# An encoder layer's expert stage: fixed blocks with one shared overflow block per four experts, and one-hots built eight at a time

## The chip, the cores and the metric

One Trainium2 chip, one of its cores. The metric is the device time of one execution in microseconds (us); lower is better. The compute engines are TensorE (PE, its weight loads PEld), VectorE (DVE), ScalarE (ACT) and GpSimd (POOL); SyncE (SP) only issues transfers here. All operands are 32-bit floats in HBM.

## The reference

One layer of a hybrid encoder over 1024 tokens of width 1024: an input projection, attention and a state-space branch, a gated merge, then a mixture of experts, an added per-layer embedding, and a final norm. The change touches only the mixture of experts:

```python
scores = jax.nn.sigmoid(jnp.dot(xf, w_router))            # 1024 tokens x 64 experts
biased = scores + router_bias
... # the 4 best of 8 groups of experts, then the 8 best experts of those groups
top_w = take(scores, top_idx) / sum * 2.5
def expert_step(acc, ew):                                 # for each of the 64 experts
    wg, wu, wd, g = ew                                    # 1024x128, 1024x128, 128x1024
    hid = jax.nn.silu(xf @ wg) * (xf @ wu)
    return acc + (hid * g[:, None]) @ wd, None
routed, _ = lax.scan(expert_step, zeros, (w_exp_gate, w_exp_up, w_exp_down, gates))
shared = (jax.nn.silu(xf @ w_sh_gate) * (xf @ w_sh_up)) @ w_sh_down      # width 256
return routed + shared
```

The inputs are drawn from a fixed seed, so the routing is fixed too: 8192 pairs of token and expert. The reference's own selection gives the 64 experts between 87 and 174 tokens each. 30 experts have more than 128 (together 622 tokens over), and seven have more than 160: experts 8, 10, 15, 22, 44, 49 and 55.

## The kernel before, in words

Each engine has its own instruction stream, ordered by semaphores; the order of work is written out by hand. Up to 905 us the projections, attention, merge and output product run (not touched). Then:

**Routing and shared expert** (905 to 1052 us). PE multiplies the router logits; DVE selects 8 experts for each token, and `cnt` and `pos` count the tokens for each expert. Each expert gets as many blocks of 128 slots as its tokens need (at least one), one after the other; a prefix sum over experts gives the first block. For each of 8 token tiles and 8 ranks, 64 pairs in all, a one-hot of the slot (POOL, L451) and a one-hot of the block times the token number (DVE, L1320) are multiplied on PE (L1734) and summed into a table `tab` of slots by blocks: which token lies in which slot. Between these products PE runs the shared expert: four groups of 16 products with the hidden weights (L1755), then for eight token tiles the product back (L1775), which DVE adds to the residual (L1341), and SP stores and reloads those tiles in pairs (L376, L380).

**Expert loop** (1052 to 1691 us). Block t: POOL gathers 128 rows of `hn_rows` by `tab` into one of two buffers (L465; slots without a token are skipped), PE transposes them (`turn_x`, L1789, 8 products), ACT and DVE copy them to SBUF, PE multiplies them with the gate and up weights (`gate_up`, L1801, 8 products of 256 columns), ACT and DVE form the hidden tile, PE transposes it (`turn_h`, L1810) and multiplies it with the down weights (`down`, L1820, 2 products of 512 columns), ACT and DVE copy the result to `yb`, and POOL stores it to `y_rows` (L473). PE's order per block is turn_x(t+1), turn_h(t-1), gate_up(t), down(t-1). PE records every product of 32-bit floats twice, so `gate_up` is 16 records and `down` 4. It reads expert and weight slot of a block from a table in registers.

SP loads the experts' weights (1.5 MB each) into a ring of 4 slots (L405): expert e+4 goes into the slot of e once the last block of e is done (`y_made`), and each issue is followed by a wait for the load before it, so two loads at most are outstanding. SP's and ACT's transfers use one hardware queue each (q1 and q10), POOL's gathers and stores a software queue (q0); all share 16 DMA engines.

**Tail** (1691 to 1875 us): for each token 8 rows of `y_rows` are gathered and summed with their gates, then embedding and final norm.

```python
SLOTS = P        # 128 slots in a block
MAXB = P         # blocks at most
RING = 4
# L1784 on: one block of the loop on PE
    turn_x(t + 1, k, m + 1)
    turn_h(t - 1, k)
    gate_up(t, (1 + k) % 2)
    down(t - 1, k)
```

Of the kernel before, what the change touches and what calls it, by code (L numbers as in the profile page):

```python
# [16 lines left out]
F32 = mybir.dt.float32  # L17
F32R = mybir.dt.float32r
I32 = mybir.dt.int32
# [29 lines left out]
MAXB = P  # L49
AHEAD = 3  # L50
SKIP = 4096
RING = 4
# [55 lines left out]
def build(nc, A, out):  # L108
# [29 lines left out]
    with ctx:  # L138
# [105 lines left out]
        ends = sb("ends", [P, E + 2], I32)  # L244
# [4 lines left out]
        wsg = sb("wsg", [P, NC, 2, SH])  # L249
        wsd = sb("wsd", [P, 2, D])  # L250
# [6 lines left out]
        blk_hot = sb("blk_hot", [P, 4, MAXB])  # L257
        slot_hot = sb("slot_hot", [P, 4, SLOTS])
        top = sb("top", [P, 2, NT, TOPK])
        blk = sb("blk", [P, 4])  # L260
        cnt = sb("cnt", [P, 6, E])

# [11 lines left out]
        h2t = sb("h2t", [P, 4, D])  # L274
        pg = sb("pg", [P, 2, D])
        pT = sb("pT", [P, 2, T])
        yhigh = sb("yhigh", [P, D])
# [5 lines left out]
        ylow = nc.alloc_sbuf_tensor_at("ylow", [P, 2 * TOPK - 4, D], F32, offset=at["wexp"])  # L283
        ypair = [ylow[:, n, :] for n in range(2 * TOPK - 4)] + [lp[:, n, :] for n in range(3)] + [yhigh[:]]
# [10 lines left out]
        def _(sp_):  # L295
# [75 lines left out]
            for e in range(RING):  # L371
                dma(wexp[:, e, :], A["w_exp"][e]).then_inc(S(f"ld_w{e}"), 16)
# [13 lines left out]
            for e in range(RING - 1):  # L386
                sp_.wait_ge(S(f"ld_w{e}"), 16)
                sp_.nop().then_inc(S("w_ready"), 1)
# [5 lines left out]
            for i in range(4):  # L394
                dma(h2t[:, i, :], h2_tiles[i]).then_inc(S(f"ld_e{i}"), 16)
            wpg_parts = wpg[:].rearrange("p c n -> p (c n)").rearrange("p (q n) -> p q n", q=E // RING)
            dma(wpg_parts[:, 0, :], A["w_ple_gate"][0]).then_inc(S("ld_last"), 16)
            with sp_.Fori(1, E // RING) as q:

                dma(wpg_parts[:, bass.ds(q, 1), :].rearrange("p a n -> p (a n)"),  # L400
                    A["w_ple_gate"][bass.ds(q, 1)].rearrange("q p n -> p (q n)")).then_inc(S("ld_last"), 16)
                for r in range(RING):
                    last = sp_.value_load(ends[0:1, bass.ds(RING * q + (r - RING), 1)], min_val=0, max_val=MAXB)
                    sp_.wait_ge(S("y_made"), last + 1)
                    dma(wexp[:, r, :], A["w_exp"][bass.ds(RING * q + r, 1)].rearrange("e p n -> p (e n)"))\  # L405
                        .then_inc(S(f"ld_w{r}"), 16)
                    k = (r - 1) % RING
                    sp_.wait_ge(S(f"ld_w{k}"), 16 * q + (16 if r >= 1 else 0))
                    sp_.nop().then_inc(S("w_ready"), 1)
            for e in range(E - 1, E):  # L410
                sp_.wait_ge(S(f"ld_w{e % RING}"), 16 * (E // RING))
                sp_.nop().then_inc(S("w_ready"), 1)


            out_tiles = out.rearrange("(i p) d -> i p d", p=P)
            for i in range(NT):
                if i + 4 < NT:
                    sp_.wait_ge(S("h3_done"), i + 1)
                    dma(h2t[:, i % 4, :], h2_tiles[i + 4]).then_inc(S(f"ld_e{i % 4}"), 16)
                sp_.wait_ge(S("out_done"), i + 1)  # L420
                dma(out_tiles[i], pg[:, i % 2, :]).then_inc(S(f"st_out{i % 2}"), 16)
# [5 lines left out]
        def _(pool_):  # L427
# [19 lines left out]
            pool_.wait_ge(S("dest_ready"), 1)  # L447
            for n in range(NT * TOPK):
                if n >= 4:
                    pool_.wait_ge(S("hot_used"), n - 3)  # L450
                nc.gpsimd.tensor_scalar(slot_hot[:, n % 4, :], const[:, C_IOTA:C_IOTA + P],  # L451
                                        dst[:, 3, n // TOPK, n % TOPK:n % TOPK + 1], None, ALU.is_equal)\
                    .then_inc(S("slot_hot"), 1)
# [34 lines left out]
            gather(0, 0)  # L488
            gather(1, 1)
            pool_.wait_ge(S("ends_ready"), 1)  # L490
            rounds = pool_.value_load(ends[0:1, E + 1:E + 2], min_val=0, max_val=MAXB // 2 - 2)
            pool_.wait_ge(S("xt_ready"), 1)
            gather(2, 0)
            pool_.wait_ge(S("xt_ready"), 2)
            gather(3, 1)
            for k in range(2):
                pool_.wait_ge(S("xt_ready"), 3 + k)
                gather(4 + k, k)
                store_y(k, k)
            with pool_.Fori(1, pool_.snap(rounds + 1)) as m:  # L500
                for k in range(2):
                    t = 2 * m + (1 + k)
                    pool_.wait_ge(S("xt_ready"), t + 2)
                    gather(t + 3, k)
                    store_y(t - 1, k)
            last = pool_.snap(2 * rounds + 3)
            store_y(last - 1, 0)
            store_y(last, 1)
            pool_.wait_ge(S("gathered0"), 8 * last + 24)
            pool_.wait_ge(S("gathered1"), 8 * last + 24)  # L510
            pool_.wait_ge(S("stored0"), 16 * rounds + 32)
            pool_.wait_ge(S("stored1"), 16 * rounds + 32)
# [1459 lines left out]
```

## Time and profile before

| | |
|---|---|
| median of 3 runs | 1863.03 us (1862.38 to 1865.44) |
| profiled execution | 1876.49 us, its span 1874.7 us |
| mean granted TensorE clock | 0.942 of full |
| PE, PEld, DVE, ACT, POOL busy | 91%, 61%, 43%, 22%, 16% of the span |
| routing and shared expert | 905.7 to 1052.9 us |
| expert loop, 94 blocks | 1052.9 to 1690.9 us |

A line `L1801 PE MATMUL psum<-wexp,xgT` is a group of TensorE records of line 1801 that writes psum from wexp and xgT. Busy time counts overlapping records of an engine once. In timelines the first number is the start, the second the length, both in us; what stands in brackets is idle time ahead and what ended it. The profiled execution is 0.7% longer than the median of the runs.

### The profile page before, as it was taken

How to read it: one execution, taken by the hardware profiler on the slowest of the kernel's cores; microseconds unless marked ns; L12 is line 12 of the kernel's file. 1: busy time of each engine (PE TensorE's matmuls, PEld its weight loads, DVE VectorE, ACT ScalarE, POOL GpSimd, SP SyncE). 2: the span in 40 equal slices, each digit the busy share in tenths (PEclk: the TensorE clock that was granted, in tenths of full speed). 3: DMA queues.
4: the chain of work that ended last, by engine and by line, in shares of the span. 5: the costliest groups of instructions: out<-in, count | busy, mean ns of one | idle time of the engine just before them, and what ended most of it. 6: DMA issues, size and time to landing. Idle time of an engine off the chain costs nothing.

```text
span 1874.7 us, 22054 instructions
## 1 busy us (share of the span) xinstructions
PE 1704.0 (91%) x6645; PEld 1145.6 (61%) x6646; DVE 805.3 (43%) x1354; ACT 417.4 (22%) x748; POOL 298.1 (16%) x432
## 2 busy tenths in 40 slices
PE   6998969999999999899849899999998999992997
PEld 5765734444477777455525567777676777762665
DVE  6479485666531111111583222222222222226785
ACT  3111143333411110111100122222221222223434
POOL 0000010000000000000036122222222222225540
PEclk9999579999999999999879999999999999995999
DMA  5691000000111100232601898778888888857881
GB/s 222 267 399 74 0 0 1 1 5 27 56 51 51 42 33 29 112 112 79 269 1 43 324 338 289 282 271 273 327 284 292 308 275 278 304 195 255 287 288 46
DMA packets 75029, 318.41 MB, mean 170 GB/s; under 512 B 14113, under 2 KB 16481, under 8 KB 65377
## 3 DMA queue, kind: packets, MB, share of 16 engines
q1 hardware_dynamic: 30192, 167.74, 25.7%
q0 software_dynamic: 36576, 116.42, 16.7%
q10 hardware_dynamic: 8208, 33.55, 4.5%
q8 instruction: 33, 0.54, 0.1%
q14 instruction: 20, 0.16, 0.0%
HBM read 233.75 MB, written 99.61 MB: 178 GB/s over the span
## 4 chain that ended last, share of the span: by engine, by line
PE 70%; issue 14%; DVE 7%; DMA 6%; POOL 1%; ACT 1%; SPq 0%; POOLq 0%; DVEq 0%; ACTq 0%
PE psum L1801 17%; PE psum L1820 8%; PE psum L1705 6%; PE psum L1630 6%; PE psum L1668 4%; PE psum L1789 4%; PE psum L1682 3%; PE psum L1684 3%; PE psum L1683 3%; PE psum L1755 3%; PE psum L1616 2%; PE psum L1646 2%; DVE h2t L1423 2%; DMA xg<-hn_rows,idx 2%; PE psum L1647 2%
## 5 line engine op out<-in xcount | busy, mean ns | idle before, releaser
L1801 PE MATMUL psum<-wexp,xgT 128*128 x1504 | 357.2, 392 | 20.4 <-issue 7.6
L1801 PEld LDWEIGHTS psum<-wexp,xgT 128*128 128x128 f32 x1504 | 283.8, 194 | 75.3 <-issue 35.7
L523 ACT ACTIVATE lp<-psum 128x128 f32<-128x128 f32 (+1 forms) x188 | 82.2, 437 | 464.7 <-PE psum L1801 324.8
L1820 PE MATMUL psum<-wexp,lp 128*128 x376 | 176.8, 592 | 1.1 <-DVE lp L1365 1.1
L1358 DVE TENSOR_TENSOR lp<-lp,psum 128x128 f32<-128x128 f32 x94 | 27.1, 288 | 326.3 <-ACT lp L523 326.3
L1630 PE MATMUL psum<-pexp,vaug 128*128 128x512 f32 x256 | 131.9, 596 | 0.0
L1789 PEld LDWEIGHTS psum<-const,xg 128*128 128x128 f32 x752 | 88.3, 142 | 61.4 <-issue 61.2
L1705 PE MATMUL psum<-wout,mergedT 128*128 128x512 f32 x256 | 114.2, 606 | 5.3 <-DMA wout<-in_w_out 5.3
L473 POOL DMA_DIRECT2D y_rows<-lp x94 | 53.6, 570 | 380.0 <-DVE lp L1371 199.9
L1371 DVE COPY lp<-psum 128x512 f32<-128x512 f32 x94 | 65.0, 692 | 110.5 <-PE psum L1820 110.5
L465 POOL DMA_INDIRECT xg<-hn_rows,idx x96 | 98.7, 1028 | 83.2 <-POOL idx L461 83.2
L523 ACT ACTIVATE pexp<-psum 128x512 f32<-128x512 f32 x128 | 76.4, 597 | 157.1 <-PE psum L1647 157.1
L1789 PE MATMUL psum<-const,xg 128*128 128x128 f32 x752 | 98.6, 274 | 11.3 <-DMA xg<-hn_rows,idx 8.2
L784 DVE TENSOR_TENSOR sg<-sg,psum 128x512 f32<-128x512 f32 x32 | 20.6, 684 | 201.5 <-ACT sg L523 201.5
L1682 PE MATMUL psum<-xh,wh 128*128 128x512 f32 x256 | 105.9, 414 | 0.0
L1078 DVE TENSOR_REDUCE smax<-psum 128x1 f32<-128x1024 f32 x64 | 78.0, 1224 | 61.5 <-PE psum L1616 61.5
L1820 PEld LDWEIGHTS psum<-wexp,lp 128*128 128x128 f32 x376 | 71.4, 190 | 51.4 <-issue 46.6
L445 POOL MEMSET tab<- 128x3 f32 x1 | 0.1, 105 | 643.3 <-ACT xnT L523 643.3
L1684 PE MATMUL psum<-xl,wh 128*128 128x512 f32 x256 | 99.9, 390 | 0.0
L1683 PE MATMUL psum<-xh,wl 128*128 128x512 f32 x256 | 99.7, 389 | 0.0
L1705 PEld LDWEIGHTS psum<-wout,mergedT 128*128 128x128 f32 x256 | 49.2, 194 | 65.3 <-issue 65.3
L1646 PE MATMUL psum<-QA,KA 128*128 128x512 f32 x128 | 83.2, 650 | 2.2 <-DMA QB<-smaxT 2.2
(271 smaller groups left out, 2517.2 us busy)
## 6 DMA issues: line engine op xcount, KB each, us to landing
wexp<-in_w_exp SPq DMA_DIRECT2D x64, 1536.0 KB, 8.1
y_rows<-lp POOLq DMA_DIRECT2D x94, 512.0 KB, 7.2
y_rows<-const ACTq DMA_DIRECT2D x1, 32768.0 KB, 89.1
wm<-in_w_merge SPq DMA_DIRECT2D x8, 1408.0 KB, 6.1
htile<-in_x SPq DMA_DIRECT2D x8, 512.0 KB, 3.6
h_rows<-htile SPq DMA_DIRECT2D x8, 512.0 KB, 2.6
hn_rows<-hntile SPq DMA_DIRECT2D x8, 512.0 KB, 2.6
h2t<-h_rows SPq DMA_DIRECT2D x8, 512.0 KB, 9.8
```

The source lines that it names most:

```text
L465: pool_.indirect_dma_start(xg[:, b, :], None, hn_rows, bass.IndirectOffsetOnAxis(idx[:, b:b + 1], 0), bounds_check=T - 1, oob_is_err=False ...
L523: return nc.scalar.activation(out_, in_, func, **kw)
L1078: v.tensor_reduce(smax[:, h, i:i + 1], psum[:, b:b + 2, :].rearrange("p k n -> p (k n)"), AX_X, ALU.max).then_inc(S("max_taken"), 1)
L1630: ins = mm(psum[:, 6 + (2 * h + qh) % 2, :], vaug[:, j, h // REP, at:at + 2 * HD], pexp[:, n % 3, :], start=(j == 0), stop=(j == NT - 1))
L1646: mm(o, KA[:, h // REP, keys], QA[:, h, cols], start=True, stop=False)
L1682: mm(o, w_hi, xh[:, c, cols], start=(c == 0), stop=False)
L1683: mm(o, w_lo, xh[:, c, cols], start=False, stop=False)
L1684: ins = mm(o, w_hi, xl[:, c, cols], start=False, stop=(c == NC - 1))
L1705: ins = mm(psum[:, 2 * (i % 2) + nh, :], mergedT[:, c, P * i:P * i + P], wout[:, c, HALF * nh:HALF * nh + HALF], start=(c == 0), stop=(c = ...
L1789: ins = tr(psum[:, c // 4, P * (c % 4):P * (c % 4) + P], xg[:, b, P * c:P * c + P], ident)
L1801: ins = mm(psum[:, 2 + b, 0:2 * F], xgT[:, b, c, :], wexp[:, bass.ds(slot, 1), 2 * F * c:2 * F * c + 2 * F].rearrange("p a n -> p (a n)"), ...
L1820: ins = mm(psum[:, 5 + nh, :], hidT[:, b, :], wexp[:, bass.ds(slot, 1), at:at + HALF].rearrange("p a n -> p (a n)"), start=True, stop=True)
```

## The change

Every expert now owns one block of 128 slots, whatever its load. Four experts form a team; behind their four blocks comes one side block, in which each of the four owns 32 slots for its tokens 128 to 159. These 64 + 16 = 80 blocks are written out in a fixed order. Tokens from 160 on go to extra blocks behind them, as many as needed, in pairs, at least 4. In a side block `gate_up` and `down` run as four products side by side, each with 32 stationary columns (the expert's own slots) and an own weight slot, and an own quarter of the PSUM partitions.

PE's order is by pairs of blocks: gate_up(t), gate_up(t+1), then turn_h, turn_x of two blocks on, down, for each of the two. The ring has 6 slots. SP issues the loads without waiting for the one before: experts e and its three neighbours, for which `last` is the same side block, become free to load together. Extra blocks use slots 4 and 5 in turn. The gather of block t+4 is issued after turn_x(t+2).

For the table, each token tile builds its eight one-hots of the slot and of the block in one DVE instruction each; ACT multiplies the token number in; they are rounded products (F32R) now. POOL has no part in it. The shared expert's products back stand between them, four ahead of the table's end and four behind. Both changes come with other places in SBUF.

```diff
-MAXB = P
+SIDE = 32
+TEAM = 4
+MAIN = E + E // TEAM
+FULL = SLOTS + SIDE
+MAXB = MAIN + T * TOPK // SLOTS
-RING = 4
+RING = 6
+SPARE = 4
...
-            with sp_.Fori(1, E // RING) as q:
...
-                for r in range(RING):
-                    last = sp_.value_load(ends[0:1, bass.ds(RING * q + (r - RING), 1)], min_val=0, max_val=MAXB)
-                    sp_.wait_ge(S("y_made"), last + 1)
-                    dma(wexp[:, r, :], A["w_exp"][bass.ds(RING * q + r, 1)].rearrange("e p n -> p (e n)"))\
-                        .then_inc(S(f"ld_w{r}"), 16)
-                    k = (r - 1) % RING
-                    sp_.wait_ge(S(f"ld_w{k}"), 16 * q + (16 if r >= 1 else 0))
...
+            for e in range(RING, E):
+                last = (TEAM + 1) * ((e - RING) // TEAM) + TEAM
+                sp_.wait_ge(S("y_made"), last + 1)
+                dma(wexp[:, e % RING, :], A["w_exp"][e]).then_inc(S(f"ld_w{e % RING}"), 16)
...
+            with sp_.Fori(1, rounds) as m:
+                for k in range(2):
+                    sp_.wait_ge(S("y_made"), 2 * m + (MAIN + k - 1))
+                    load_extra(2 * m + k, k)
...
-            for n in range(NT * TOPK):
-                if n >= 4:
-                    pool_.wait_ge(S("hot_used"), n - 3)
-                nc.gpsimd.tensor_scalar(slot_hot[:, n % 4, :], const[:, C_IOTA:C_IOTA + P],
...
+            for t in range(MAIN):
+                pool_.wait_ge(S("xt_ready"), t + 3)
+                gather(t + 4, t % 2)
+                store_y(t, t % 2)
...
+            def scale_blk(i):
+                act.wait_ge(S("blk_one"), i + 1)
+                if i >= 2:
+                    act.wait_ge(S("hot_used"), i - 1)
+                f(blk_hot[:, i % 2], blk_one[:], ACT.Copy, scale=tok1[:, i:i + 1]).then_inc(S("blk_hot"), 1)
...
+                v.tensor_tensor(blk_one[:], bcast(iota[:], 1, TOPK),
+                                bcast(dst[:, 2, i, :], 2, MAXB), ALU.is_equal).then_inc(S("blk_one"), 1)
+                if i >= 2:
+                    dve.wait_ge(S("hot_used"), i - 1)
+                v.tensor_tensor(slot_hot[:, i % 2], bcast(const[:, C_IOTA:C_IOTA + SLOTS], 1, TOPK),
+                                bcast(dst[:, 3, i, :], 2, SLOTS), ALU.is_equal).then_inc(S("slot_hot"), 1)
...
+            block_rows()
+            pairs_of(0)
+            hidden_shared(0)
+            pairs_of(1)
+            hidden_shared(1)
+            pairs_of(2)
+            hidden_shared(2)
+            pairs_of(3)
+            hidden_shared(3)
+            for i in range(4, NT):
+                pairs_of(i)
+                add_shared(i - 4)
...
+            shared_gate_up(1)
+            shared_gate_up(2)
+            fill_slots(0)
+            fill_slots(1)
+            shared_gate_up(3)
+            fill_slots(2)
+            fill_slots(3)
+            pe.wait_ge(S("sh_taken"), 4)
+            for i in range(4):
+                shared_down(i)
+                fill_slots(4 + i)
...
+                n = SLOTS // len(weights)
                 for c in range(NC):
-                    ins = mm(psum[:, 2 + b, 0:2 * F], xgT[:, b, c, :],
-                             wexp[:, bass.ds(slot, 1), 2 * F * c:2 * F * c + 2 * F].rearrange("p a n -> p (a n)"),
-                             start=(c == 0), stop=(c == NC - 1))
+                    for q, slot in enumerate(weights):
+                        own_rows = slice(n * q, n * q + n)
+                        ins = mm(psum[own_rows, 2 + b, 0:2 * F], xgT[:, b, c, own_rows],
+                                 wexp[:, slot, 2 * F * c:2 * F * c + 2 * F], start=(c == 0), stop=(c == NC - 1))
...
+            for t in range(0, MAIN, 2):
+                weights = []
+                for k in range(2):
+                    weights.append(weights_of(t + k))
+                    gate_up(t + k, k, weights[k], t == 0)
+                for k in range(2):
+                    turn_h(t + k, k)
+                    turn_x(t + 2 + k, k, t // 2 + 1)
+                    down(t + k, k, weights[k], t == 0)
```

## Rows read from the trace of the kernel before

**Rows 1.** The page: busy time of TensorE and its weight loads, of the other engines
```profile
PE 1704.0 (91%) x6645; PEld 1145.6 (61%) x6646; DVE 805.3 (43%) x1354; ACT 417.4 (22%) x748; POOL 298.1 (16%) x432
```
**Rows 2.** Two windows of the expert loop: us, PE, PEld, DVE, ACT, POOL, clock, DMA share, GB/s
```profile
1051.00:1115.00 64.00, 57.66 (x248) 43.75 (x249) 14.94 (x32) 11.77 (x24) 15.29 (x26) 0.92 0.93 352
...
1499.00:1563.00 64.00, 62.02 (x284) 46.11 (x283) 18.68 (x40) 14.73 (x30) 17.80 (x30) 1.00 0.81 276
```
**Rows 3.** The stores of line 473: count, ns min/median/max, first and last start
```profile
L473 POOL DMA_DIRECT2D y_rows<-lp x94: 531/570/583, 1068.1 to 1690.8; - x94
```
**Rows 4.** Timeline of TensorE over one block of the loop
```profile
1112.40 3.72 PE L1801 MATMUL psum<-wexp,xgT 128*128 x16
1115.95 1.88 PE L1820 MATMUL psum<-wexp,lp 128*128 x4
1117.67 1.04 PE L1789 MATMUL psum<-const,xg 128*128 128x128 f32 x8
1118.55 0.27 PE L1810 MATMUL psum<-const,lp 128*128 128x128 f32 x1
1118.82 1.56 PE L1801 MATMUL psum<-wexp,xgT 128*128 x6
```
**Rows 5.** Timeline of TensorE early in the span: products on tiles of 64 and 32 columns
```profile
105.50 3.71 PE L1548 MATMUL psum<-Ug,wsu 128*64 128x128 f32 x64 [0.78 <-ACT wsu L523]
...
85.74 0.31 PE L1523 MATMUL psum<-cblk,bbz 128*32 128x32 f32 x4
85.98 0.41 PE L1524 MATMUL psum<-cblk,vp 128*128 128x32 f32 x2
86.23 0.61 PE L1526 MATMUL psum<-cblk,vp 128*128 128x32 f32 x4
86.67 0.28 PE L1520 MATMUL psum<-cblk,vp 128*128 128x32 f32 x1
```
**Rows 6.** All weight loads of line 405
```profile
DMA to landing us min/median/max: 7.1/8.0/11.2
```
**Rows 7.** The weight loads of line 405 issued in 1090 to 1120 us
```profile
L405 SPq DMA_DIRECT2D wexp<-in_w_exp x5: 333/333/337, 1091.9 to 1118.0; - x5
```
**Rows 8.** The gathers of line 465 issued in the same 1090 to 1120 us
```profile
DMA to landing us min/median/max: 7.1/7.2/8.1
```
**Rows 9.** The gathers of line 465 issued in 1425 to 1440 us
```profile
DMA to landing us min/median/max: 6.7/9.3/10.8
```
**Rows 10.** Timeline around one late gather
```profile
1436.51 3.72 PE L1801 MATMUL psum<-wexp,xgT 128*128 x16 [0.30 <-issue]
...
1445.43 1.07 PE L1789 MATMUL psum<-const,xg 128*128 128x128 f32 x8 [3.49 <-DMA xg<-hn_rows,idx]
...
1447.68 6.42 PE L1801 MATMUL psum<-wexp,xgT 128*128 x16 [0.97 <-DVE xgT L1352]
...
1456.72 3.72 PE L1801 MATMUL psum<-wexp,xgT 128*128 x16
```
**Rows 11.** Windows over routing and shared expert, columns as in rows 2
```profile
942.00:967.00 25.00, 0.01 (x1) 0.00 (x0) 23.72 (x40) 0.00 (x0) 0.68 (x1) 0.55 0.00 0
967.00:1019.00 52.00, 50.50 (x207) 30.46 (x207) 24.21 (x83) 1.79 (x3) 40.17 (x65) 0.95 0.00 1
```
**Rows 12.** Groups of instructions in 900 to 1060 us
```profile
L451 POOL TENSOR_SCALAR slot_hot<-const,dst 128x128 f32<-128x128 f32 x64 | 40.8, 644 | 67.8 <-DVEq L1276 59.3 <-PE psum L1734 7.6
L1775 PE MATMUL psum<-wsd,shT 128*128 128x512 f32 x64 | 27.7, 594 | 1.6 <-DVEq L1335 1.6
L1264 DVE TENSOR_REDUCE dst<-oh 128x8 f32<-128x512 f32 x16 | 11.0, 686 | 0.5
L1341 DVE TENSOR_TENSOR h1t<-h1t,psum 128x1024 f32<-128x1024 f32 x4 | 4.9, 1221 | 10.6 <-PE psum L1775 10.6
```
**Rows 13.** Timeline: the last wait for the residual, and the loop's first product
```profile
1044.90 1.22 DVE L1341 TENSOR_TENSOR h1u<-h1u,psum 128x1024 f32<-128x1024 f32 x1 [3.49 <-DMA h1u<-h_rows]
...
1052.88 0.71 PE L1801 MATMUL psum<-wexp,xgT 128*128 x1
```

More of the change, by code:

```diff
@@ L261, in build @@
         cnt = sb("cnt", [P, 6, E])
+        iota = sb("iota", [P, MAXB])
+        place = sb("place", [P, 4, E])
         shT = sb("shT", [P, 2, T])
@@ L370, in _ @@
                 dma(h1p[k][:], h1_pairs[k]).then_inc(S(f"ld_g{k}"), 16)
-            for e in range(RING):
+            for e in range(SPARE):
                 dma(wexp[:, e, :], A["w_exp"][e]).then_inc(S(f"ld_w{e}"), 16)
@@ L753, in square_of @@
                 own.wait()
-                own.add(f(junk, h2t[:, i % 4, :], ACT.Square, accum_out=stat[:, 0, i:i + 1]))
+                own.add(f(junk, h2t[i % 4], ACT.Square, accum_out=stat[:, 0, i:i + 1]))
                 own.wait()
@@ L1226, in _ @@
                                                in1=rt[:, SEL, i, :], op0=ALU.add, op1=ALU.mult))
+            numbers = const[:, C_IOTA:C_IOTA + P]
+            TEAM_NO, AT_MAIN, TO_SIDE, TO_EXTRA = range(4)
+            own.add(v.tensor_copy(iota[:, 0:P], numbers))
+            tsc(iota[:, P:MAXB], numbers[:, 0:MAXB - P], float(P), ALU.add)
+            tsc(place[:, TEAM_NO], numbers[:, 0:E], 1.0 / TEAM, ALU.mult, -(TEAM - 1) / (2 * TEAM), ALU.add)
+            own.wait()
+            tsc(place[:, TEAM_NO], place[:, TEAM_NO], ROUND, ALU.add)
@@ L1790, in turn_x, with gate_up @@
                 ins.then_inc(S("xt_ready"), 1)
-            def gate_up(t, b, early=False):
-                expert = pe.value_load(rows[0:1, bass.ds(t, 1)], min_val=0, max_val=E - 1)
-                slot = pe.value_load(rows[1:2, bass.ds(t, 1)], min_val=0, max_val=RING - 1)
-                pe.wait_ge(S("w_ready"), expert + 1)
+            def gate_up(t, b, weights, early=False):
                 pe.wait_ge(S("xa"), t + 1)
@@ L1823, in down, with weights_of @@
                 ins.then_inc(S("y_made"), 1)
-            pe.nop().then_inc(S("y_made"), 1)
+            def weights_of(t):
+                team, n = t // (TEAM + 1), t % (TEAM + 1)
+                experts = [TEAM * team + n] if n < TEAM else [TEAM * team + k for k in range(TEAM)]
+                for e in experts[-1:]:
+                    pe.wait_ge(S(f"ld_w{e % RING}"), 16 * (e // RING + 1))
+                return [e % RING for e in experts]
+            loads = [len(range(SPARE + k, E, RING)) for k in range(2)]
@@ new lines, in _ @@
+            pe.wait_ge(S("ends_ready"), 1)
+            rounds = pe.value_load(ends[0:1, 0:1], min_val=2, max_val=(MAXB - MAIN) // 2)
+            with pe.Fori(1, rounds) as m:
+                t = 2 * m + (MAIN - 2)
+                for k in range(2):
+                    pe.wait_ge(S(f"ld_w{SPARE + k}"), 16 * m + 16 * loads[k])
+                    gate_up(t + k, k, [SPARE + k])
+                for k in range(2):
+                    turn_h(t + k, k)
+                    turn_x(t + 2 + k, k, m + MAIN // 2)
+                    down(t + k, k, [SPARE + k])
@@ L1852, in _ @@
+            first = pe.snap(2 * rounds + (MAIN - 2))
+            for k in range(2):
+                pe.wait_ge(S(f"ld_w{SPARE + k}"), 16 * rounds + 16 * loads[k])
+                gate_up(first + k, k, [SPARE + k])
+            for k in range(2):
+                turn_h(first + k, k)
+                down(first + k, k, [SPARE + k])
+            pe.wait_ge(S("ld_last"), 16 * (2 * NC + 4))
             for k in range(4):
```

459 lines of the change are left out of this document (225 added, 234 removed).

## The prediction

> **What bounds the kernel now.** I read first the page's busy times, then the windows over the expert loop and a timeline of one of its blocks, then the transfers, and last the windows over the routing. TensorE is busy for 91% of the span, the others for less than half [rows 1]. In an undisturbed part of the loop it is busy for 62.0 of 64 us at full clock, beside a DMA share of 0.81 [rows 2]: the loop is TensorE's. One block is 3.55 us of gate and up products, 1.72 of down, 0.88 of input transposes and 0.27 of the hidden one, 6.42 us from gate_up to gate_up [rows 4]. The loop has 94 blocks, as many as there are stores [rows 3], and runs from 1052.88 [rows 13] to the last store at 1690.8 [rows 3]: 638 us, 6.79 a block. What lies above 6.42 is mostly a few late gathers. At 1445 PE waits 3.49 us for one; the step takes 1447.68 - 1436.51 = 11.17 us, and the next, its first product at a lower clock, 9.04 [rows 10]: 7.4 us lost. That was where weight loads follow each other closely; gathers took up to 10.8 us there [rows 9].
>
> The routing is different. From 942 to 967 PE does nothing while DVE is busy 23.7 of 25 us; then for 52 us PE alternates between shared products and the table's small ones, with POOL busy for 40 [rows 11] at 0.644 us a one-hot [rows 12].
>
> **The blocks.** The reference's routing gives 94 blocks of 128 before, and the trace has them. After: 64 own blocks, 16 side blocks, and one extra block for each of the seven experts above 160 tokens, rounded to pairs: 8. In all 88. In a row at 6.42 that is 6 x 6.42 = 39 us less.
>
> **A block's length.** The same products are in a common block; register reads for expert and slot go, and two gate_ups follow each other. I take 6.35 us (6.42 if nothing is gained; 6.2 if the hidden transpose hides). A team of five blocks is 31.8 us.
>
> **The side block** decides. Its gate_up has 8 x 4 products with 32 stationary columns, 64 records in place of 16, its down 16 in place of 4. One after the other they would each stream all columns: 4 x (3.55 + 1.72) = 21 us, 15.8 more. Side by side they cost as much as one. No row shows four 32-column tiles with different data, so I bound it: the dearest end is 15.8 more a team, the cheapest nothing. The nearest row has two tiles of 64 columns, alternating: 64 records of 128 columns in 3.71 us [rows 5], 0.058 each. Whole-array records of 128 columns, the input transposes, take (1.04 - 0.27) / 7 = 0.11 [rows 4]. So two tiles ran at once, although each product is two records on the same tile. And records of 32 columns come fast: four take 0.24 us from start to start (85.74 to 85.98) with entering and leaving the mode, where four of the whole array take 0.44 [rows 5]. Eight records for each of gate_up's steps thus issue in under 0.5 us, about the 0.44 that the step streams anyway. I take full overlap, with 0.5 us a team for four changes of mode.
>
> The Trainium skill, page "TensorEngine Tiling (Array Packing)", section Key Properties, says that changing the tiling mode drains the engine; the rows agree, 0.24 us where 32-column records alone would need about half. The skill's page "TensorE: Matmul & The Clock Gate", section Measured speedup vs the span model, has three column tiles 2.38 times as fast, not three times. By that, an estimate, a side block would be some 1.4 us longer, 22 us over 16 teams, and the sum would end at 1852.
>
> **Weights.** Four loads become free at each side block's end. Half of the teams have that block first in its pair; there load e is needed by the second gate_up after it, 2.87 + 3.55 = 6.4 us later. A load lands after 8.0 us in the median, 7.1 to 11.2 [rows 6]: 1.6 us late, 0.8 a team on average (0.4 to 2.4). In the other half 12.8 us are left, enough. What SP queues behind its wait are only later loads and parts of wpg.
>
> **Gathers.** A gather is still needed two blocks after its issue, about 10 us. Per team 6.3 MB of weights, about 2.1 of gathers and 2.6 of stores go in 31.8 us: 346 GB/s. Windows of the loop run at 276 with share 0.81, and at 352 with 0.93 [rows 2], so this is near the most that the queues do, not above it. Five loads 6.5 us apart [rows 7] left gathers at 7.1 to 8.1 us [rows 8], in time; four others made one land after 10.8 [rows 9], too late. After the change each team has four loads queued at once. Bounds: no late gather, 0; one in every team, 7.4 us. I take one in six teams, 1.2 us a team: the loads leave some 6 us free behind them, and they end a queue, where before they began one.
>
> **Extra blocks.** Eight at 6.35 are 51 us. But the load for blocks 82, 84 and 86 is issued only when the down product of two blocks before is done, 2.87 us ahead of its use: 8.0 - 2.87 = 5.1 us of waiting, three times, and after each the clock falls as in rows 10, some 2 us: 21. Together 72.
>
> **The loop:** 16 x (31.8 + 0.5 + 0.8 + 1.2) = 549, + 72, + 3 for a cold start = 624 in place of 638: 14 us less. Of the 39 us for fewer blocks, 21 go to the extra blocks' loads.
>
> **Routing.** POOL's one-hots go. DVE has per token tile five operations of 512 elements at 0.69 [rows 12], four small ones (0.7), the slot one-hot of 1024 at 1.22 [rows 12], the block one-hot of 1152 at 1.37: 6.7 us, 54 for eight. To that come 5.3 for longer position sums, 2.8 for the shared hidden tiles and 4.9 for four residual adds: 67 from about 938, and some 5 of waiting for the fourth shared product, since the hidden tile's product stands in DVE's order between tiles 3 and 4 and holds the later ones. The table is there at about 1011. PE has 78 shared records, the table's products and half of the 27.7 us of products back [rows 12] by then, some 55 us, beside it. ACT's scaling of 1152 elements, about 1.2 us a tile, hides under DVE's 6.7; if it did not, 9 us would be added. Behind the table stand four products back, 14 us, the last add, and the stores and transposes that took 6 us before (last wait for a reload ending at 1044.90, first product at 1052.88 [rows 13]). The loop starts at about 1033 or 1034, 19 us earlier (10 to 26; cold products and the residual's reload are the risk). The tail is not changed.
>
> **Sum:** the profiled 1876.5 - 14 - 19 = 1843.5. The profiled execution lies 13.5 us above the median of the runs, so 1830.
>
> **Rivals.**
> - TensorE alone sets the loop: no late gather, weights nearly in time. Teams take 32.3, extra blocks 64, routing 22 less: 517 + 64 = 581, 57 less, in all 79: 1784. For it: five spaced loads without a late gather [rows 7, 8]. Against: the transfers would need all they ever reached here. Chance 0.16.
> - Slower, by the side blocks: four tiles overlap only in twos, because the two records of a product lie on one tile and the next tile's stand behind them. A side block is 5.3 us longer; late gathers go: teams 38.4, loop 614 + 75 = 689, 51 more: 1863 + 51 - 19 = 1895. It decides from 2.1 us a team upward (the loop may reach 657). With no overlap at all: about 2065. The two tiles of rows 5 speak against both, but could not show a limit of two. Chance 0.14, of which 0.03 for none.
> - Slower, by late gathers: one in most teams, as in rows 10. In half of the teams: 36.8 a team, 664: 1870; in all: 1929. It also turns at 2.1 us a team over my sum, at late gathers in 45% of the teams. For it: 346 GB/s and four loads at once; three such stretches in the trace had one. Chance 0.13.
> - The routing doesn't get shorter, since the shared products back wait behind the table on PE: 1849. Chance 0.05.
>
> **Numbers.** The forecast has 0.52, its own range 1808 to 1852. A measurement of this kernel tells about 0.2%, 3.7 us, from no change. Faster: the forecast, the first rival and the last, less a little at the edge: 0.70. Same: 0.05. Slower: 0.25. The range reaches from the first rival to the half overlap, 1784 to 1894.
>
> **What would show it.** In the profile after: 88 stores; side-block gate_up groups of 64 records with a span of 3.6 to 3.8 us (7 if overlap is in twos); PE waiting some 1.6 us for weights in every second team, and 5 us three times near the end; gathers with a median of 8 to 9 us and few late; the first gate_up at about 1033. The forecast is wrong if the side blocks are long, if late gathers come in most teams, or if the table is not ready by 1015.

## The result, and the profile after

| | before | after |
|---|---|---|
| median, 7 runs each, same chip | 1864.14 us (1860.74 to 1866.08) | 1872.63 us (1868.38 to 1875.67) |
| ratio, 95% interval | | 1.0051 [1.0035, 1.0066] |
| profiled execution, its span | 1876.49, 1874.7 us | 1875.67, 1873.9 us |
| expert loop, first to last product | 1052.9 to 1689.4 us | 1030.7 to 1689.9 us |
| blocks | 94 | 88 |

The change makes the kernel 8.5 us slower; 1830 was forecast. The profiled execution of before lies 12 us above the median of its runs and that of after 3 us, so the two traces differ by 0.8 us the other way. In them the routing is 22.2 us shorter, and a loop with six blocks fewer is 22.7 us longer. The trace of before flatters the new loop: in the first experiment below the same old loop takes 625.8 us (1028.5 to 1654.3), and against that the new one is 33 us longer.

The page after, beside [rows 1]. PE is busy for 29 us less in a span as long, so the time went into waiting.

```profile
PE 1674.8 (89%) x7367; PEld 1090.4 (58%) x7367; DVE 801.4 (43%) x1323; ACT 418.5 (22%) x738; POOL 247.0 (13%) x350
```

Windows after, columns as in [rows 2]: two of the main loop, the eight extra blocks, 500 us of the loop, and the main loop as a whole.

```profile
1030.00:1094.00 64.00, 56.80 (x324) 41.21 (x326) 15.61 (x33) 12.65 (x26) 16.28 (x27) 0.97 0.85 318
1490.00:1554.00 64.00, 60.76 (x395) 43.11 (x394) 16.77 (x37) 13.24 (x28) 15.09 (x26) 0.97 0.80 303
1614.00:1690.00 76.00, 56.91 (x227) 41.24 (x220) 13.94 (x31) 10.62 (x23) 13.14 (x23) 0.87 0.50 181
...
1060.00:1560.00 500.00, 453.46 (x2816) 312.74 (x2815) 127.11 (x273) 100.06 (x205) 123.00 (x207) 0.96 0.81 310
...
1030.68:1614.60 583.92, 531.48 (x3283) 368.03 (x3281) 149.34 (x320) 117.67 (x240) 142.97 (x241) 0.96 0.80 308
```

In the same 500 us before, PE was busy for 23 us more, at a higher clock:

```profile
1060.00:1560.00 500.00, 476.71 (x2136) 355.42 (x2137) 137.32 (x295) 108.07 (x221) 132.18 (x220) 0.99 0.84 298
```

**Routing.** Timeline, beside [rows 11 to 13]: the table's last step ends at 1011.12, and the first gate_up starts at 1030.68 in place of 1052.88.

```profile
1010.81 0.31 DVE L1384 SCALAR_TENSOR_TENSOR tab<-psum,empty 128x144 f32<-128x144 f32 x1
...
1030.68 5.56 PE L1858 MATMUL psum<-wexp,xgT 128*128 128x256 f32 x25
```

**The side block.** Timeline of PE. 80 records are an own block's 16 and a side block's 64; they take 7.31 us, where two own blocks take 7.07. The side block's down takes 1.92 us beside 1.88.

```profile
1061.06 7.31 PE L1858 MATMUL psum<-wexp,xgT 128*32 128x256 f32 x80
...
1069.28 1.92 PE L1876 MATMUL psum<-wexp,lp 128*32 128x512 f32 x16
...
1072.18 1.88 PE L1876 MATMUL psum<-wexp,lp 128*128 128x512 f32 x4
...
1489.52 7.07 PE L1858 MATMUL psum<-wexp,xgT 128*128 128x256 f32 x32
```

**Where it waits.** Waits of the loop: us in total, times, longest.

```profile
PE psum L1858 <- DMA wexp<-in_w_exp: 36.2, 11, 6.2
PE psum L1845 <- DMA xg<-hn_rows,idx: 34.5, 14, 4.6
```

Eight of the weight waits lie in every second team, 17.9 us together. The other three, 18.3 us, are the extra pairs', in the timeline of the end. From pair to pair the steps are 18.6, 21.6 and 21.0 us:

```profile
1614.60 7.17 PE L1858 MATMUL psum<-wexp,xgT 128*128 128x256 f32 x32
...
1633.16 10.01 PE L1858 MATMUL psum<-wexp,xgT 128*128 128x256 f32 x32 [5.98 <-DMA wexp<-in_w_exp]
...
1654.77 9.45 PE L1858 MATMUL psum<-wexp,xgT 128*128 128x256 f32 x32 [6.20 <-DMA wexp<-in_w_exp]
...
1675.77 4.45 PE L1858 MATMUL psum<-wexp,xgT 128*128 128x256 f32 x10 [6.14 <-DMA wexp<-in_w_exp]
```

Landing times of the gathers issued in 1060 to 1560 us, after; before, the same view gives a median of 6.7.

```profile
DMA to landing us min/median/max: 3.9/9.1/14.0
```

Twelve of the 14 gather waits lie behind the loop's start, and all of these are on odd blocks, the second of a pair. The timeline of one:

```profile
1466.42 1.04 PE L1845 MATMUL psum<-const,xg 128*128 128x128 f32 x8
...
1468.56 1.03 POOL L475 DMA_INDIRECT xg<-hn_rows,idx  x1 [0.85 <-POOL idx L471]
...
1469.12 1.04 PE L1845 MATMUL psum<-const,xg 128*128 128x128 f32 x8
...
1470.81 0.57 POOL L483 DMA_DIRECT2D y_rows<-lp  x1 [1.22 <-DVE lp L1421]
1471.38 0.20 POOL L471 CAST idx<-tab 128x1 int32<-128x1 f32 x1
...
1472.43 1.03 POOL L475 DMA_INDIRECT xg<-hn_rows,idx  x1 [0.85 <-POOL idx L471]
...
1479.06 1.04 PE L1845 MATMUL psum<-const,xg 128*128 128x128 f32 x8
...
1485.19 1.87 PE L1845 MATMUL psum<-const,xg 128*128 128x128 f32 x8 [3.26 <-DMA xg<-hn_rows,idx]
1486.85 2.83 PE L1876 MATMUL psum<-wexp,lp 128*128 128x512 f32 x4
```

The landing time of the gather issued at 1472.43:

```profile
DMA to landing us min/median/max: 12.7/12.7/12.7
```

The transposes and the down products after the wait are slower (1.87 and 2.83 us for what takes 1.04 and 1.88). Then the **lead**, the time from a gather's issue to the moment at which PE wants its rows. A buffer is free when its transposes end, and PE is ready for the next block in it one pair of blocks later. The first gather of the pair is issued 1468.56 - 1466.42 = 2.14 us after its buffer's transposes began, and PE wants it at 1479.06: a lead of 10.5 us. The second one's transposes begin at 1469.12, but GpSimd waits until 1470.81 to issue the first block's store, and the gather goes out 3.31 us after that beginning. PE is ready for it at 1485.19 - 3.26 = 1481.93: a lead of 9.5 us.

The second gathers also land later. Taken apart, the 34 first gathers of a pair in 1060 to 1560 us land after 8.1 us in the median and none is late. The 35 second ones land after 10.3 us, and the twelve late ones among them after 9.9 to 14.0 us. Before, every gather stood behind a store and went out 1114.65 - 1111.29 = 3.36 us after its transposes' start. Its lead was no larger (2 x 6.42 - 3.36 = 9.5 us), but it landed in 6.7 us:

```profile
1111.29 1.04 PE L1789 MATMUL psum<-const,xg 128*128 128x128 f32 x8
...
1113.01 0.57 POOL L473 DMA_DIRECT2D y_rows<-lp  x1 [4.19 <-PE psum L1789]
1113.58 0.20 POOL L461 CAST idx<-tab 128x1 int32 x1
1114.65 1.03 POOL L465 DMA_INDIRECT xg<-hn_rows,idx  x1 [0.86 <-POOL idx L461]
```

### The profile page after: what moved, and what is told of

It reads as the page before. It is cut to its first block, busy times and chain, and to the rows that moved or that the text cites. A ratio compares the mean times of both kernels' runs of the same rounds, so it can differ in the third digit from the quotient of the medians.

```text
span 1873.9 us, 19324 instructions
## 1 busy us (share of the span) xinstructions
PE 1674.8 (89%) x7367; PEld 1090.4 (58%) x7367; DVE 801.4 (43%) x1323; ACT 418.5 (22%) x738; POOL 247.0 (13%) x350
## 4 chain that ended last, share of the span: by engine, by line
PE 61%; DMA 15%; issue 14%; DVE 7%; POOL 2%; ACT 1%; SPq 0%; POOLq 0%; DVEq 0%
PE psum L1858 12%; DMA xg<-hn_rows,idx 9%; PE psum L1759 6%; PE psum L1684 6%; PE psum L1876 6%; PE psum L1722 4%; DMA wexp<-in_w_exp 3%; PE psum L1738 3%; PE psum L1845 3%; PE psum L1736 3%; PE psum L1737 3%; PE psum L1796 2%; PE psum L1670 2%; PE psum L1700 2%; PE psum L1701 2%
## 5 line engine op out<-in xcount | busy, mean ns | idle before, releaser
L1858 PE MATMUL psum<-wexp,xgT 128*128 128x256 f32 (+1 forms) x2176 | 335.2, 391 | 36.2 <-DMA wexp<-in_w_exp 36.2
L1858 PEld LDWEIGHTS psum<-wexp,xgT 128*128 128x128 f32 (+1 forms) x2176 | 260.7, 158 | 126.6 <-issue 54.0
L1876 PE MATMUL psum<-wexp,lp 128*128 128x512 f32 (+1 forms) x544 | 175.3, 613 | 0.8 <-DVE lp L1415 0.8
L530 ACT ACTIVATE lp<-psum 128x512 f32<-128x512 f32 (+1 forms) x176 | 76.9, 437 | 443.1 <-PE psum L1858 315.1
L1845 PE MATMUL psum<-const,xg 128*128 128x128 f32 x704 | 96.5, 282 | 37.0 <-DMA xg<-hn_rows,idx 34.5
L1415 DVE COPY lp<-psum 128x128 f32<-128x128 f32 x88 | 25.7, 292 | 216.5 <-PE psum L1864 216.5
L1845 PEld LDWEIGHTS psum<-const,xg 128*128 128x128 f32 x704 | 82.3, 146 | 55.2 <-DMA xg<-hn_rows,idx 43.7
L475 POOL DMA_INDIRECT xg<-hn_rows,idx x90 | 92.4, 1027 | 77.5 <-POOL idx L471 71.6
L1421 DVE COPY lp<-psum 128x512 f32<-128x512 f32 x88 | 60.4, 686 | 70.1 <-PE psum L1876 45.3
L1876 PEld LDWEIGHTS psum<-wexp,lp 128*128 128x128 f32 (+1 forms) x544 | 58.8, 158 | 51.6 <-issue 49.9
L1402 DVE COPY xgT<-psum 128x512 f32<-128x512 f32 x88 | 60.9, 692 | 58.4 <-PE psum L1845 58.4
```

The costliest lines, as they stand in the source:

```text
L475: pool_.indirect_dma_start(xg[:, b, :], None, hn_rows, bass.IndirectOffsetOnAxis(idx[:, b:b + 1], 0), bounds_check=T - 1, oob_is_err=False ...
L530: return nc.scalar.activation(out_, in_, func, **kw)
L1845: ins = tr(psum[:, c // 4, P * (c % 4):P * (c % 4) + P], xg[:, b, P * c:P * c + P], ident)
L1858: ins = mm(psum[own_rows, 2 + b, 0:2 * F], xgT[:, b, c, own_rows], wexp[:, slot, 2 * F * c:2 * F * c + 2 * F], start=(c == 0), stop=(c == ...
L1876: ins = mm(psum[own_rows, 4 + 2 * b + nh, :], hidT[:, b, own_rows], wexp[:, slot, at:at + HALF], start=True, stop=True)
```

## The experiments

Theories for the loop: (A) the four weight loads released at once hold gathers up; (B) the traffic as a whole lengthens the landing; (C) GpSimd issues the second gather of a pair too late. "To before" is the ratio to the kernel before on the same chip; in brackets stands its 95% interval. Differences between kernels that are given "by the ratios" carry the intervals of both, some 5 us.

**Routing alone.** The kernel before with the new table building and the new order of shared products, its own blocks and loop.

> The kernel before with the change's way of building the table alone (one-hots eight at a time, shared products back between them); blocks, ring and loop are those of before. If the change loses all it loses in the expert loop, the loop starts at 1030 to 1034 us here as in the changed kernel (1030.7), lasts its 638 us, and the time is 18 to 24 us under the kernel before, near 1842. If the earlier start is paid back inside the loop (the loop then starts into traffic that it did not meet before), the loop grows by as much and the time is within 6 us of before.

Measured: 1844.52 us, to before 0.9903 [0.9868, 0.9938]. The routing is worth about 18 us; the loop starts at 1028.5 and its gather waits are few (6.4 us). So by the ratios the new blocks and loop cost 28 us on top of this kernel.

**Theory A, loads spaced.**

```diff
-                sp_.wait_ge(S("y_made"), last + 1)
+                sp_.wait_ge(S("y_made"), last + 1 + (e - RING) % TEAM)
```

> The changed kernel, with the four loads that become free together issued one per block. Theory A (four loads queued at once hold up the gathers and stores behind them): the 14 late gathers (34.5 us) fall to 4 or fewer, the 8 weight waits of odd teams stay at 2 to 3 us each, and the time falls by 25 to 45 us. Rival B (the loop's traffic as a whole is too much for the queues): about as many late gathers as before, time within 8 us of the changed kernel. Rival C (only the second gather of a pair is issued too late on its engine, whatever the loads do): late gathers stay on odd blocks, 10 or more of them.

Measured: 1874.22 us, 1.0055 [1.0028, 1.0083]. The weights' landing falls from a median of 15.4 us to 9.5. The gathers' does not fall (9.6 us, 9.1 in the changed kernel), and PE waits more for the loads, which are now issued later. Its waits:

```profile
PE psum L1858 <- DMA wexp<-in_w_exp: 49.6, 18, 6.3
...
PE psum L1845 <- DMA xg<-hn_rows,idx: 28.5, 15, 3.7
```

**Theory A, two loads outstanding.**

```diff
                 dma(wexp[:, e % RING, :], A["w_exp"][e]).then_inc(S(f"ld_w{e % RING}"), 16)
+                sp_.wait_ge(S(f"ld_w{(e - 1) % RING}"), 16 * ((e - 1) // RING + 1))
```

> The changed kernel, with each load's issue followed by a wait for the load before it, as in the kernel before, so at most two are outstanding. Theory A: late gathers fall, but less than with one load per block, since loads still follow each other without a gap: 5 to 10 late ones, 10 to 25 us gained. Rival B: as many late gathers, within 8 us. Rival C: unchanged.

Measured: 1871.40 us, 1.0032 [1.001, 1.0053]; 16 waits for gathers, 34.9 us in total, and their landing is 9.1 us as in the changed kernel. Theory A falls: neither spacing the loads nor limiting them to two shortens the gathers' landing.

**Theory C, both gathers first.**

```diff
-            for t in range(MAIN):
-                pool_.wait_ge(S("xt_ready"), t + 3)
-                gather(t + 4, t % 2)
-                store_y(t, t % 2)
+            for t in range(0, MAIN, 2):
+                for k in range(2):
+                    pool_.wait_ge(S("xt_ready"), t + k + 3)
+                    gather(t + k + 4, k)
+                for k in range(2):
+                    store_y(t + k, k)
```

> The changed kernel, with GpSimd issuing both gathers of a pair before the two stores. The second gather then starts about 1 us sooner and stands ahead of one store in its queue. Theory C: most of the 14 late gathers go, 20 to 40 us gained. Theory A: each late gather is shorter by 1 to 3 us (they wait 1.5 to 4.6 now), half of them go, 15 to 30 us gained, the weight waits stay. Rival B: the stores land later instead and DVE and ACT wait for them; within 8 us.

Measured: 1848.39 us, 0.9917 [0.989, 0.9944], 25 us under the changed kernel by the two ratios. Both gathers go 2.15 us after their transposes' start, and the second ones land after 9.5 us in the median in place of 10.3. Stores now go later, and DVE and ACT wait for their buffers; PE's own waits for DVE and ACT stay at 3.5 us in all:

```profile
ACT lp L532 <- DMA y_rows<-lp: 126.7, 37, 6.0
DVE lp L1423 <- DMA y_rows<-lp: 93.9, 32, 4.6
...
PE psum L1847 <- DMA xg<-hn_rows,idx: 19.7, 14, 3.7
```

**Theory C, indices converted once.** To the last kernel:

```diff
+            nc.gpsimd.tensor_copy(idx[:, 4:], tab[:, 0:MAIN]).then_inc(S("gidx"), 1)
+            pool_.wait_ge(S("gidx"), 1)
...
-                nc.gpsimd.tensor_copy(idx[:, b:b + 1], tab[:, bass.ds(t, 1)])\
-                    .then_inc(S("gidx"), 1)
-                pool_.wait_ge(S("gidx"), t + 1)
```

> The kernel with both gathers of a pair ahead of its two stores, and in addition the table's 80 columns converted to integers once ahead of the loop, so that no conversion and no wait for it (0.18 + 0.85 us in the timeline of the changed kernel) stands before each gather. Theory C (the gather of the second block of a pair is issued too late on GpSimd): the second gather gains some 2 us of lead, the first 1; late gathers in the loop fall from 11 waits (19.9 us) to 3 to 5 (under 8 us), their cold products go too, and the time falls from 1848 to about 1836. Rival (the software queue takes a landing time that grows as gathers stand closer to each other and to the stores): the landing median grows by what the lead gains, and the time stays at 1846 to 1850.

Measured: 1830.35 us, 0.9796 [0.9763, 0.9829]. The size came true and the reason did not. The timeline has the gather 1.91 us after the transposes' start, only 0.24 sooner: most of the 0.85 us read as waiting for the conversion is still there. But the landing in 1060 to 1560 fell from 9.2 us in the median to 7.7 (first gathers 8.6 to 6.8, second ones 9.5 to 8.8), and the waits with it:

```profile
1441.09 1.04 PE L1852 MATMUL psum<-const,xg 128*128 128x128 f32 x8
...
1443.00 1.06 POOL L480 DMA_INDIRECT xg<-hn_rows,idx  x1 [7.05 <-PE psum L1852]
...
1443.79 1.04 PE L1852 MATMUL psum<-const,xg 128*128 128x128 f32 x8
...
1445.70 1.02 POOL L480 DMA_INDIRECT xg<-hn_rows,idx  x1 [1.64 <-DVE lp L1428]
...
1446.72 0.58 POOL L488 DMA_DIRECT2D y_rows<-lp  x1
```
```profile
PE psum L1852 <- DMA xg<-hn_rows,idx: 12.0, 10, 2.4
```

**The indices alone,** in the changed kernel's own order:

> The changed kernel with its own order of gathers and stores on GpSimd, and only the table's 80 columns converted to integers once ahead of the loop; the gather after the first of a pair still stands behind the store. Theory (lead decides, and 1 us of it is worth as much wherever it comes from): with both gathers first this edit gave 18 us; here each gather also goes 1 us earlier and the late ones fall from 14 waits (35 us) to about 10 (20 us): 1850 to 1858. Rival (the edit pays only where the two gathers follow each other, since here the second one waits for the store anyway): 1865 to 1873.

Measured: 1864.37 us, 0.9983 [0.9958, 1.0009]; to after's ratio 0.0068 less, 13 us. The delays are 1.89 and 2.57 us in place of 2.14 and 3.31, and the gather waits 29.3 in place of 34.5. The time lies between the two expectations. This trace has landing times for the second gathers alone; their median is 10.9 us, so here the landing did not get shorter. The order brings 25 us by these ratios, the indices 13, both together 48. The 10 us above their sum are no more than the intervals of the four ratios together allow.

**Theory B, hardly any weight traffic.**

```diff
-                dma(wexp[:, e % RING, :], A["w_exp"][e]).then_inc(S(f"ld_w{e % RING}"), 16)
+                dma(wexp[:, e % RING, 0:P], A["w_exp"][e][:, 0:P]).then_inc(S(f"ld_w{e % RING}"), 16)
```

> The changed kernel, in which each load of an expert from 6 on brings only the first 128 of its 3072 columns; it leaves out nearly all weight traffic of the loop's 64 own and 16 side blocks, the extra blocks' loads stay. Theory B (the total traffic of weights, gathers and stores makes gathers late): nearly all late gathers go (35 us), with them the weight waits of the odd teams (18 us) and most of the cold products (some 12 us): about 1808. Theory C alone (GpSimd issues the second gather too late, whatever the traffic): only the 18 us of weight waits and some 5 us of cold products go, 12 or so late gathers stay: about 1850. Between the two the number of late gathers tells how much of their lateness is the landing time under traffic and how much the issue.

Measured: 1804.35 us, 0.9657 [0.9624, 0.9691], theory B's 1808. In the main loop's window the rate is 170 GB/s and the clock 1.00. GpSimd's order is unchanged. The trace has landing times for the second gathers of the pairs alone; they are 5.0 us in the median, 10.3 in the changed kernel, and two waits for gathers are left:

```profile
1060.00:1560.00 500.00, 496.49 (x3251) 350.72 (x3250) 147.14 (x317) 116.28 (x237) 140.94 (x236) 1.00 0.53 170
```
```profile
DMA to landing us min/median/max: 3.2/5.0/12.6
```
```profile
PE psum L1845 <- DMA xg<-hn_rows,idx: 7.1, 2, 3.6
```

So B and C are two sides of one race. Without the weights' traffic the landing fits the lead as it is; with it, GpSimd's order decides which gathers miss. Theory B says how to shorten the landing, but not why it rose: before, gathers landed in 6.7 us beside 298 GB/s, after in 9.1 beside 310. One thing that differs is that GpSimd's four transfers of a pair (gather, store, gather, store) now follow each other closely, where before a store and a gather came every 6.4 us. No run separates that from the traffic. This trace also gives the undisturbed pair, 12.31 us with two own blocks (1205.00 to 1217.31) and 12.82 with a side block:

```profile
1205.00 7.07 PE L1858 MATMUL psum<-wexp,xgT 128*128 128x256 f32 x32
...
1217.31 7.21 PE L1858 MATMUL psum<-wexp,xgT 128*128 128x256 f32 x80
...
1230.13 7.17 PE L1858 MATMUL psum<-wexp,xgT 128*128 128x256 f32 x32
```

**Side blocks in one tile.**

```diff
-                return [e % RING for e in experts]
+                return [e % RING for e in experts[-1:]]
```

> The changed kernel, in which a side block's gate, up and down products are those of an own block: one whole-array product each with the weights of the team's fourth expert, 16 and 4 records in place of 64 and 16. It leaves out the work of the other three experts of each side block. If the four column tiles overlap fully, as the starts in the profile say, nothing but up to 0.5 us a team for the changes of mode goes: the same time within 0 to -8 us (1865 to 1873 beside a before of 1865). If the side blocks hide a cost that the starts do not show (the records' issue, their weight loads), more than 1 us a team goes: under 1856.

Measured: 1870.57 us, 1.0029 [1.0006, 1.0053]: 4 us under the changed kernel, the intervals overlapping. Its undisturbed pairs all take 12.3 us, so 16 x 0.5 = 8 us left the array's work, and part of them came back as waiting for gathers, 47.1 us in place of 34.5:

```profile
PE psum L1845 <- DMA xg<-hn_rows,idx: 47.1, 21, 4.0
```

**The extra pairs, without their loads.**

```diff
-            with sp_.Fori(1, rounds) as m:
-                for k in range(2):
-                    sp_.wait_ge(S("y_made"), 2 * m + (MAIN + k - 1))
-                    load_extra(2 * m + k, k)
```

> The changed kernel without the weight loads of the extra pairs behind the first: blocks 82 to 87 use the weights that blocks 80 and 81 had. It prices the three waits of 6.0 to 6.2 us at blocks 82, 84 and 86. If they cost what they show and the cold products behind them, 18.3 + 4 = 22 us go: about 1850. Rival: those waits only cover late gathers and buffers that would be waited for anyway, then about half comes back: 1860 or more.

Measured: 1846.09 us, 0.9877 [0.9845, 0.991]: by the ratios 32 us under the changed kernel, more than the 22 expected. In the traces the extra pairs take 26 us less (49.1 us in place of 75.3): the waits go, and with them the slower products behind them. The main loop, which the edit does not touch, takes 6 us less.

**The extra pairs, loads earlier:** slots 4, 5 and 0, 1 in turn.

```diff
+            sp_.wait_ge(S("y_made"), MAIN)
+            for k in range(2):
+                load_extra(2 + k, k)
+            half = sp_.value_load(ends[0:1, 1:2], min_val=1, max_val=(MAXB - MAIN) // 4)
+            with sp_.Fori(1, half) as m:
+                for j, slot in ((0, SPARE), (1, 0)):
+                    for k in range(2):
+                        sp_.wait_ge(S("y_made"), 4 * m + (MAIN - 4 + 2 * j + k + 1))
+                        load_extra(4 * m + (2 * j + k), slot + k)
```

> The changed kernel with only the four slots for the weights of the extra pairs, so that their loads are issued a pair earlier. The three waits of 6 us and the cold products behind them go: about 1849, as in the kernel that has no such loads at all (1846). Rival: half of the gain is lost to the traffic of earlier loads: 1856 to 1862.

Measured: 1848.24 us, 0.9901 [0.9867, 0.9934], 28 us under the changed kernel: the early loads bring all but 4 us of what leaving them out brings.

**All three repairs:** gathers first, indices ready, loads earlier.

> The kernel with both gathers of a pair first and the integer table, and in addition four weight slots (4, 5, 0, 1) for the extra pairs in turn, so that the load of an extra block is issued a whole pair earlier, 12.8 us or more ahead of its use; the number of extra pairs is rounded up to an even one, 4 as before. If the three waits of the extra blocks are only a matter of lead, they go, and it is some 20 us under the kernel with the first two edits alone: about 1816 to 1828. Rival: four more outstanding loads push gathers or stores behind them, and 10 us or less remain of the gain: 1828 to 1838.

Measured: 1807.43 us (1802.34 to 1814.65), 0.9675 [0.9639, 0.9712], better than both kernels. The extra pairs run at 12.4 us (start 1570.45 in the timeline of PE), and the loop moves 335 GB/s at a DMA share of 0.86:

```profile
1570.45 7.17 PE L1872 MATMUL psum<-wexp,xgT 128*128 128x256 f32 x32
...
1582.86 7.07 PE L1872 MATMUL psum<-wexp,xgT 128*128 128x256 f32 x32
```
```profile
PE psum L1859 <- DMA xg<-hn_rows,idx: 16.6, 13, 2.7
PE psum L1872 <- DMA wexp<-in_w_exp: 13.5, 10, 2.5
```

**The old loop, indices converted early.** To the routing-alone kernel:

```diff
+                if landed is not None:
+                    pool_.wait_ge(S(f"gathered{b}"), landed)
                 nc.gpsimd.tensor_copy(idx[:, b:b + 1], tab[:, bass.ds(t, 1)])\
...
-                    pool_.wait_ge(S("xt_ready"), t + 2)
-                    gather(t + 3, k)
+                    gather(t + 3, k, t + 2, 16 * m + 32)
```

> The kernel before with the new routing and its own blocks and loop (run r1, 1844), and its gathers helped in the way that the old order allows: the index is converted as soon as the buffer's previous gather has landed, so that the gather is issued about 1 us sooner after the transposes. It asks whether the old blocks profit as the new ones did (23 us on top of the new order), or whether the fixed blocks are worth their own 6 x 6.4 us. The old loop has only two late gathers behind its start (some 6 us with their cold products). If lead is what late gathers lack, at most 3 to 5 us go: about 1840, so that the repaired kernel with fixed blocks (1807) keeps over 30 us on it. Rival: the old loop too is held by gathers in ways that its waits do not show: under 1832.

Measured: 1845.34 us, 0.9884 [0.9851, 0.9916], the same as routing alone. But the edit did not do what it was meant to. On GpSimd an earlier block's store, which waits for DVE, stands ahead of the conversion, and the gather still goes out 1203.98 - 1200.60 = 3.38 us after the transposes' start (3.36 in the kernel before):

```profile
1200.60 1.04 PE L1819 MATMUL psum<-const,xg 128*128 128x128 f32 x8
...
1202.32 0.57 POOL L474 DMA_DIRECT2D y_rows<-lp  x1 [3.68 <-DVE lp L1397]
...
1203.98 1.03 POOL L466 DMA_INDIRECT xg<-hn_rows,idx  x1 [0.90 <-POOL idx L460]
```

So no run shows what an earlier gather is worth to the old loop. Its waits for gathers, 6.4 us in the routing-alone kernel, leave little room. Against that loop, unrepaired, the fixed blocks with all three repairs are worth 0.9884 - 0.9675 = 0.021 of before, 39 us. That this is close to 6 x 6.42 for six blocks is partly chance: it also holds the teams' shorter blocks and, against them, 16.6 + 13.5 = 30 us of waits that are left.

## Why the prediction was wrong

- **Routing:** 19 us forecast, 22.2 in the trace; table at 1011 as forecast, and about 18 us by itself on the chip. Right.
- **Block counts and the side block:** 88 blocks, full overlap, 0.5 us a side block for everything. Right. The two-tile rows [rows 5] were the nearest neighbour, and four tiles behaved as they did. The Trainium skill, page "TensorE: Matmul & The Clock Gate", section Measured speedup vs the span model, would by the estimate in the prediction have made a side block 1.4 us longer; here the pair with one is 0.51 us longer, so the measurement decides against it.
- **A team undisturbed:** (2 x 12.82 + 3 x 12.31) / 2 = 31.3 us; 32.3 was taken. This erred by 1.0 us towards slower, 16 us in all, and hid as much of the error below.
- **Weights in odd teams:** 1.6 us each was forecast, 17.9 / 8 = 2.2 measured, plus slower products behind them. Slightly low.
- **Extra pairs:** 72 us forecast, 1689.9 - 1614.6 = 75.3 measured. Right. What the prediction did not do was ask whether this needs to be: two weight slots were free, and they are worth 22 to 28 us (the last repair on top of the others, and alone).
- **Late gathers: the step that failed.** The prediction said: "I take one in six teams, 1.2 us a team: the loads leave some 6 us free behind them, and they end a queue, where before they began one." Measured were 12 late gathers in 16 teams behind the start. Main loop: 1614.6 - 1030.7 = 583.9 us, where undisturbed teams would take 16 x 31.3 = 501. Of the 83 us between, 34.5 are gather waits and 17.9 weight waits, together all of PE's idle time in this stretch (583.9 - 531.5). The other 30 are busy time: slower products, at a mean clock of 0.96. If all of these 30 us belong to the gathers, a late gather cost (34.5 + 30) / 14 = 4.6 us, which is an upper bound. That is less than the 7.4 of [rows 10], but there were over four times as many as forecast. The sum had 32 us for all of this: 19 for gathers, 13 for weights.
- **Why that step failed.** It took the landing time from five loads 6.5 us apart [rows 7, 8] and reasoned on the order of loads in the queue. The two kernels of theory A show that neither spacing the loads nor limiting them shortens the landing. It had 346 GB/s as "near the most that the queues do, not above it", and gave that no price, although gathers were already landing in 10.8 us in such a stretch [rows 9]. And it gave every gather the same lead: "needed two blocks after its issue, about 10 us". In pairs the second gather stands behind a store that waits for DVE, 9.5 us are left, and its landing is 10.3 in the median. The part on the change named that order ("the gather of block t+4 is issued after turn_x(t+2)") but the prediction never laid it on GpSimd's timeline.
- **Balance:** of the loop's 659 us, 624 were forecast. The teams took 35 more (83 us above undisturbed teams, where the sum had 32 for waits and 16 too many for the teams themselves) and the extra pairs 3 more; the cold start's 3 lie in the teams. The routing's 3 more run the other way. Against the profiled 1843.5 that is 1875.7; against the medians the miss is 42.6, since 13.5 were taken off for before's profiled execution and after's lies only 3 above its own.
- **Rivals:** the one that came true is "slower, by late gathers", given 0.13. It put the turning point 2.1 us a team above the sum, 34.3 + 2.1 = 36.4; the teams took 36.5. Its 1870 for late gathers in half of the teams is close to 1872.6 partly by luck: there were more late gathers, each was cheaper, and the undisturbed teams were shorter.

**What stays open:** why the gathers' landing rose from 6.7 to 9.1 us at about the same rate, and more so for the second of a pair. Also why, with both gathers first, converting the indices once shortens their landing. It moves their issue by 0.24 us, leaves their order, and takes 80 small conversions off GpSimd; no run separates these, and in the changed kernel's own order the same edit did not shorten the landing of the second gathers. Whether an even larger distance (a third gather buffer) would remove the 16.6 us of gather waits that are left wasn't tried.

## What to carry to other kernels

Where a prefetch has a fixed lead (here two buffers), write down for each transfer from which instruction to which the lead runs, on the issuing engine's own timeline, with everything queued before it. Compare it with the landing time that the new kernel's traffic and order will give, not with that of the old one, and with its upper end, not its median. Here 9.5 us of lead had been enough beside a landing of 6.7; beside one of 10.3, up to 14.0, it cost more than six blocks gave. Put what must land ahead of what only has to leave, on a queue that carries both.

## What the runs showed of the hardware

- Four column tiles of 32 with different weights and inputs ran fully side by side: 64 gate and up records and 16 down records cost 0.51 us together over an own block's 16 and 4.
- The landing of the second gathers of a pair, 10.3 us in the median, fell to 5.0 with nearly all weight traffic gone (170 GB/s), while spacing the loads or limiting them to two left that of all gathers at 9.6 and 9.1. The rate alone does not set it. All gathers landed in 6.7 us at 298 GB/s before, 9.1 at 310 after, and 7.7 at 336 with gathers first and indices ready.
- A stall of PE costs more than its length here: 3.26 us of waiting were followed by 1.87 and 2.83 us for products of 1.04 and 1.88.
